# The first conditioning columns of a hybrid decoder layer, with the weights as the stationary operand

### What is the reference?

```
def reference(x, c, positions, w_ada, b_ada, norm1_g, w_in, ...):
    # D = 1024, T = 512 tokens, one layer, float32
    mod = jax.nn.silu(c) @ w_ada[layer] + b_ada[layer]          # (1, 6144)
    sh1, sc1, g1, sh2, sc2, g2 = jnp.split(mod[:, None, :], 6, axis=-1)
    h = rmsnorm(x, norm1_g[layer]) * (1.0 + sc1) + sh1          # needs sh1 and sc1
    proj = h @ w_in[layer]
    q, k, v, ga, gb, z, xbc, dt = jnp.split(proj, offsets, axis=-1)
    ...                                                         # attention and SSD side by side
    x = x + g1 * (merged @ w_out[layer])
    h2 = rmsnorm(x, norm2_g[layer]) * (1.0 + sc2) + sh2
    x = x + g2 * moe_ffn(h2, ...)
    return x
```

### What was edited?

TensorE no longer makes rows and turns them. Each 128x128 block of the weights becomes the stationary operand and the column of `silc` the moving one, so that 128 finished elements of `mod` come out as a column on 128 partitions. There are 4 x 2 x 4 x 4 = 128 such products of one column, in place of 32 products of 512 columns (64 records) and 16 turning products of one column (32 records). ScalarE's four row copies and the semaphores around them go. The columns build up in PSUM banks 0 to 3, and VectorE adds the bias once all eight units are used.

```
@@ scalar engine @@
-            for j in range(4):
-                a.wait_ge(S["mod_used"], 2 * j + 2)
-                A(acc[0:1, j, :], psum[0:1, (7, 5)[j % 2], :], ACT.Copy).then_inc(S["row_ev"], 1)
@@ tensor engine, step "mod" @@
                     if tag == 0:
                         pe.wait_ge(S["silu_c"], 1)
-                    wait(pe, S["row_ev"], tag - 1)
                     for h, u in enumerate(s["us"]):
                         raw_wait(pe, u)
                         rows = raw[u["n"] % RING].rearrange("p (k n) -> p k n", n=512)
-                        for kk in range(4):
-                            k = 4 * h + kk
-                            ins = M(psum[0:1, (7, 5)[tag % 2], :], silc[:, k:k + 1], rows[:, kk, :], start=(k == 0),
-                                    stop=(k == KD - 1))
+                        for b in range(4):
+                            for kk in range(4):
+                                k = 4 * h + kk
+                                ins = M(psum[:, b, tag:tag + 1], rows[:, kk, b * P:(b + 1) * P], silc[:, k:k + 1],
+                                        start=(k == 0), stop=(k == KD - 1))
                         ins.then_inc(S["mod_used"], 1)
-                    for j in ((tag - 1,) if tag < 3 else (2, 3)):
-                        if j < 0:
-                            continue
-                        pe.wait_ge(S["row_ev"], j + 1)
-                        for b in range(4):
-                            ins = M(psum[:, 6, 4 * j + b:4 * j + b + 1], acc[0:1, j, b * P:(b + 1) * P],
-                                    ones[0:1, 0:1], start=True, stop=True)
-                        ins.then_inc(S["mod_ps"], 1)
@@ vector engine, take_mod @@
-                    v.wait_ge(S["mod_ps"], 4)
-                    TT(shT[:, j * 4:j * 4 + 4], psum[:, 6, j * 4:j * 4 + 4], colp[:, j * 4:j * 4 + 4], ALU.add).then_inc(
+                    v.wait_ge(S["mod_used"], 8)
+                    TT(shT[:, j * 4:j * 4 + 4], psum[:, 0:4, j], colp[:, j * 4:j * 4 + 4], ALU.add).then_inc(
                         S["mod_ev"], 1)
```

More of the change, by code:

```diff
@@ L556, in sem @@
                 S[n] = ctx.enter_context(nc.semaphore(n))
-        sem("vec_line", "act_line", "pool_line", "consts", "params", "params_act", "row_ev", "x_in", "half_done", "proj_done",
-            "proj_free", "hi_done", "lo_done", "mod_used", "mod_ps", "mod_ev", "par_T", "par_ev",
+        sem("vec_line", "act_line", "pool_line", "consts", "params", "params_act", "x_in", "half_done", "proj_done",
+            "proj_free", "hi_done", "lo_done", "mod_used", "mod_ev", "par_T", "par_ev",
             "silu_c", "xr_ready", "xT_ps", "h_tmp", "h_hi", "h_lo", "small_hi", "small_lo", "dt_ps", "smallT_ps", "smallT_ev",
```

### What did one profiled run look like?

One profiled execution on the slowest core, in us unless ns is written; L12 is line 12 of the kernel. 1 busy time (PEld: TensorE's weight loads), 2 busy tenths in 40 slices (PEclk: granted clock), 3 DMA queues, 4 the chain that ended last, 5 costly groups with the idle time before them and its releaser, 6 DMA issues.

```text
span 1811.3 us, 22786 instructions
## 1 busy us (share of the span) xinstructions
PE 1567.9 (87%) x7266; PEld 1222.8 (68%) x7267; DVE 1311.6 (72%) x1672; ACT 935.7 (52%) x1152; POOL 294.3 (16%) x280
## 2 busy tenths in 40 slices
PE   6899889899898998999996679999998899999950
PEld 1676666687677676677775467877776678777730
DVE  2695856466775867867757677888886658888849
ACT  2335536433333243342522367888785658888830
POOL 2000000000100201002002522222223222222210
PEclk9899999999999999999997889999998999999975
DMA  8121121164333233221523379999997759999948
GB/s 289 49 92 66 48 74 47 62 210 159 110 100 117 73 100 118 94 70 47 196 92 117 114 255 342 372 373 359 365 368 287 268 217 376 366 350 356 360 163 360
DMA packets 108834, 361.43 MB, mean 200 GB/s; under 512 B 19932, under 2 KB 30368, under 8 KB 81856
## 3 DMA queue, kind: packets, MB, share of 16 engines
q1 hardware_dynamic: 81120, 295.20, 44.5%
q0 software_dynamic: 22688, 45.29, 6.7%
q10 hardware_dynamic: 4928, 19.78, 2.7%
HBM read 352.18 MB, written 43.66 MB: 219 GB/s over the span
## 4 chain that ended last, share of the span: by engine, by line
PE 56%; DVE 17%; DMA 15%; ACT 6%; issue 5%; ACTq 1%; SPq 0%; DVEq 0%; POOL 0%; POOLq 0%
PE psum L1493 15%; PE psum L1495 15%; PE psum L1494 14%; DMA rawm<-in_w_exp_up 8%; DMA rawm<-in_w_exp_down 4%; DVE ring L1029 2%; PE psum L859 2%; DVE ofin L1111 2%; DVE cv L2051 1%; ACT ring L951 1%; PE psum L1687 1%; PE psum L1740 1%; ACT hl L1275 1%; PE psum L1647 1%; DVE hl L1826 1%
## 5 line engine op out<-in xcount | busy, mean ns | idle before, releaser
L1029 DVE TENSOR_TENSOR ring<-rawm,ring 128x2048 fp32r<-128x2048 f32 x189 | 429.3, 2287 | 46.4 <-ACT ring L951 45.8
L951 ACT ACTIVATE ring<-rawm 128x2048 fp32r<-128x2048 f32 x189 | 362.4, 1918 | 83.7 <-DMA rawm<-in_w_exp_down 42.5
L1493 PE MATMUL psum<-ring,xT 128*128 128x512 f32 x528 | 223.1, 422 | 25.2 <-DVE ring L1029 20.3
L1826 DVE TENSOR_TENSOR hl<-raw,hl 128x2048 fp32r<-128x2048 f32 x59 | 135.0, 2292 | 113.3 <-ACT hl L1275 112.6
L1495 PE MATMUL psum<-ring,xT 128*128 128x512 f32 x528 | 210.8, 399 | 0.0
L1494 PE MATMUL psum<-ring,xT 128*128 128x512 f32 x528 | 210.0, 398 | 0.0
L1493 PE MATMUL psum<-hl,hT 128*128 128x512 f32 x416 | 170.5, 410 | 6.3 <-DVE hT L2131 3.5
L804 POOL DMA_INDIRECT y_rows<-yb,row_of x64 | 98.8, 1543 | 447.6 <-ACT yb L993 427.3
L1494 PE MATMUL psum<-hl,hT 128*128 128x512 f32 x416 | 164.9, 396 | 0.0
L1495 PE MATMUL psum<-hl,hT 128*128 128x512 f32 x416 | 164.8, 396 | 0.0
L1493 PEld LDWEIGHTS psum<-ring,xT 128*128 128x128 f32 x528 | 101.8, 193 | 52.5 <-DVE ring L1029 18.9
(11 more groups left out here) (374 smaller groups left out, 2945.4 us busy)
## 6 DMA issues: line engine op xcount, KB each, us to landing
rawm<-in_w_exp_down SPq DMA_DIRECT2D x64, 1024.0 KB, 9.6
rawm<-in_w_exp_gate SPq DMA_DIRECT2D x64, 1024.0 KB, 12.0
rawm<-in_w_exp_up SPq DMA_DIRECT2D x64, 1024.0 KB, 14.9
raw<-in_w_in SPq DMA_DIRECT2D x36, 1024.0 KB, 5.1
modraw<-in_w_ada SPq DMA_DIRECT2D x64, 256.0 KB, 2.9
ysum<-y_rows ACTq DMA_DIRECT2D x16, 1024.0 KB, 9.0
raw<-in_w_ada SPq DMA_DIRECT2D x8, 1024.0 KB, 10.1
raw<-in_w_branch_b SPq DMA_DIRECT2D x8, 1024.0 KB, 5.4
```

The lines of the kernel that those rows point to most:

```text
L951: A(ring[:, slot, 1, :], rawm[slot][:], ACT.Copy).then_inc(S["m_hi2"], 1)
L1029: TT(ring[:, slot, 0, :], rawm[slot][:], ring[:, slot, 1, :].bitcast(F32), ALU.subtract).then_inc(S["m_lo2"], 1)
L1493: M(dst, lhs(0), rhs(0), start=first, stop=False)
L1826: TT(hl[:, slot, 0, :], raw[slot][:], hl[:, slot, 1, :].bitcast(F32), ALU.subtract).then_inc(S["lo_done"], 1)
```

### How fast was the old version?

| | |
|---|---|
| time, median of 3 runs | 1826.3 us (1824.06 to 1830.0) |
| profiled execution | 1813.22 us, span 1811.3 us, granted TensorE clock 0.948 |
| TensorE matmul busy | 1567.9 us (87%) |
| TensorE weight loads busy | 1222.8 us (68%) |
| VectorE busy | 1311.6 us (72%) |
| ScalarE busy | 935.7 us (52%) |
| GpSimd busy | 294.3 us (16%) |
| chain that ended last, by engine | PE 56%; DVE 17%; DMA 15%; ACT 6%; issue 5% |
| a 1 MB unit of `w_ada` into `raw`, issue to landing | median 10.1 us |
| a 1 MB unit of `w_in` into `raw`, issue to landing | median 5.1 us |

### What was expected?

TensorE was taken to bound the stage, with a serial path behind it: 28 records at full clock and 228 x 0.215 = 49 us put step h 16 us later, so 1826.3 + 16 = 1842 us, range 1816 to 1846.

### Did it help?

The kernel now needs 0.79% more time.

| | before | after |
|---|---|---|
| time, median of 5 runs | 1826.3 us (1824.06 to 1830.0) | 1840.08 us (1837.02 to 1842.95) |
| ratio | | 1.0079, 95% interval 1.0062 to 1.0097 |
| profiled execution, span | 1813.22 us, 1811.3 us | 1837.02 us, 1835.1 us |
| granted TensorE clock by the record | 0.948 | 0.949 |

The change makes the kernel slower by 0.79% by the ratio, and by 13.8 us by the medians. The profiled execution of the kernel before is 13 us shorter than its median, and 8 us shorter than the shortest of the 13 that were timed beside the experiments; the one of after is 3 us shorter than its median. So the two spans differ by more (23.8 us) than the kernels do.

What follows compares the result with a forecast made beforehand.

Steps and rivals of the forecast that it cites:

- step h: Work that follows this early stage and its splits; forecast to start at 73 us instead of 56.5, 16 us later.
- the splits: ScalarE's high and VectorE's low splits before step h; forecast to follow their loads, the low ones ending near 49 us.
- the stage lies on the path one for one: All that follows hangs on step h, so its 16 us delay adds 16 us to 1826.3 us.
- one-column products leave the array all but idle and the clock at half: TensorE's clock falls in this stage, so a record costs 0.22 us; slower given 0.54.
- the clock would be up for the first 3 us of the stage: TensorE's first 28 records run at full clock; the clock falls some 3 us into the stage.
- The size of a record: A TensorE weight load and one moving column: 0.11 us at full clock, 0.215 us in the sum after the fall.
- What freeing ScalarE is worth: Splits no longer held by the last row copy: 6 to 7 us gained at full clock, perhaps 8 with shorter TensorE idle.
- the forecast of 1819 us: Opposite case: weight loads count as activity, TensorE's clock stays at 1.00, giving 1819 us; faster by over 0.3% given 0.34.

### Why was the prediction right?

**The outcome, and its cause.** The kernel became 13.8 us slower (1840.08 against 1826.3 us, ratio 1.0079, interval 1.0062 to 1.0097). The main cause is TensorE's clock: the products that move one column each, 256 records back to back over 54.7 us, never raised it from half to full. So each record, a weight load with its product, took 0.214 us, where the row products and their turning had taken about 33 us in all (16.9 to 50.2). Of these 21 us more, 5 stood in a wait before: step h came 6.2 us behind TensorE's last turning product, since it waited for the splits, and 1.2 us behind its last product now. That leaves the 16.3 us by which step h came later. With the same 256 weight loads and 128 moving columns in place of one, the clock rose 3 us into the stage, a record took 0.109 us, the stage 30.4 us, and the kernel 1814.78 us. With the clock raised ahead of the stage by other products, the untouched one-column products came 20 times in 2 us, and 11 times in 2 us after the clock had fallen to 0.50, while TensorE never paused. So it is the clock, and not the cost of a load with its product, that made them slow.

**That the stage lies on the path one for one: right for this change, within 2.5 us.** The prediction took every microsecond of a later step h as a microsecond of the end. Step h started 16.3 us later; the first copies of a projection result and of `wT` and the squares ahead of the expert layers came 15.1, 16.7 and 17.9 us later; the medians differ by 13.8 us, with an interval of 11 to 18. Where step h came earlier, the medians moved by more than it: 7.4 us for 3.85 with only the last row copy moved behind the splits, 11.5 us for 5.5 with 128 moving columns. No trace shows where these further 4 and 6 us come from.

**That one-column products leave the array all but idle and the clock at half: right, and it decided the sign.** The prediction read this from a fall that came less than 3 us after TensorE had stopped, and could show no long stretch of such products; it gave the case 54 in 100, about the odds that this evidence bears. The long stretch is shown by the runs: 54.7 us of one-column products without a rise, and a fall to 0.50 in windows in which TensorE was busy for 100% of the time. The Trainium skill, "TensorE: Matmul & The Clock Gate", Part 1 (The HAM clock gate), says that the default is the throttled clock and that activity releases it. The runs agree: the kernels started at half clock, and the stage with 128 moving columns rose some 3 us in. Being busy in the trace's sense was not enough to release it or to keep it.

**That the clock would be up for the first 3 us of the stage: wrong.** The prediction took the stage to start at 19.45 us at full clock, from a timeline whose window began at 20 us and a PEclk of 1.00, and let the clock fall 3 us later. No fall took place in the changed kernel, as the clock wasn't up. In fact the row products start at 16.94 us at half clock, with weight loads 0.85 us apart, and raise the clock at 19.6. The one-column products start at 16.84 us and run at half throughout. The two slips cancel: 2.6 us of earlier start against some 3 us for 28 records counted at 0.11 in place of 0.214. The end of the products was forecast for 71.5 us and came at 71.6, and step h, forecast for 73, at 72.81. The time was forecast to 2 us (1842 against 1840.08), and this was partly luck.

**The size of a record: right.** 0.11 us at full clock, read from the turning products whose weights had one row, and 0.215 at half. The run with 128 moving columns measured 0.109 with weights of 128 rows, and the changed kernel 0.214. The Trainium skill, "TensorE: Matmul & The Clock Gate", Part 2 (LDWEIGHTS), says that the time of a weight load goes by its columns and not by its rows. The traces agree: 0.11 us with one row and 0.109 with 128 rows.

**What freeing ScalarE is worth: right in mechanism, 1 to 3 us too large at step h.** The prediction put the earlier step h at 6 to 7 us at full clock, or 8 with a shorter idle gap of TensorE, which gave 1819 us. With row products kept and only the last row copy moved behind the two splits, step h started 3.85 us earlier (52.64 against 56.49 us) and the kernel took 1818.85 us, ratio 0.9960 with an interval of 0.9947 to 0.9974. With 128 moving columns it started 5.5 us earlier (50.95), and the kernel took 1814.78 us. Both times lie at the forecast of 1819 us or below it, though the stage gave less. In the changed kernel the gain is there and can't be seen: both splits were done at 68.7 us, 3 us before the products ended, so the slow products bury it.

**What the prediction's sums left out: the slow projection products behind the gap.** Before, TensorE stood still for 6.09 us ahead of step h, the clock fell to 0.50 at 53.7 us, and the first projection products ran at half for some 5 us (58.8 to 64.0). After, TensorE goes from the stage into step h with the clock at half already, and the products raise it 2.3 us after they begin (75.14 to 77.44 us). This fits the 1.2 us that are given back between step h (16.3 us later) and the first copy of a projection result (15.1 us later).

### What carries over to other kernels?

Putting the larger matrix on the stationary side of a matrix-vector product trades moving columns for weight loads. With the clock up for most of the stage the two were close here (30.4 us against 33). With one moving column TensorE stayed at half clock for 54.7 us although it never paused, and fell to it from full when the clock had been raised ahead. Equal copies of the vector as 128 moving columns took no longer than the load alone (0.109 us a record against 0.11) and turned 1840 us into 1815. Before such a trade, look whether what waits is TensorE at all: moving one copy of ScalarE behind two splits gave 0.4% with the products as they were.

### What did the runs show of the hardware that was not expected?

- The granted clock in the record was 1.00 from the start of the span, also where the engine ran at half: to 77.4 us in the changed kernel (0.214 us a record, then projection products 0.43 us apart) and to 19.6 us in the kernel before (weight loads 0.85 us apart, 0.43 after). The two kernels' mean clocks, 0.948 and 0.949, therefore hide some 58 us that the changed kernel ran longer at half clock ahead of its first rise. The Trainium skill, "TensorE: Matmul & The Clock Gate", Part 1 (HAM trace caveats), warns that the events of the clock in a trace have been seen to be unreliable and should be cross-checked. These two traces bear the warning out, by the distances above.
- The clock fell from 1.00 to 0.50 under a stream of one-column products that kept TensorE busy in every window (20, then 15, then 11 records in 2 us).
- The same row products raised the clock 2.7 us after the first of them in one kernel (16.94 to 19.6 us) and 5.4 us after it in another (17.14 to about 22.5 us), which moved the last turning products by 1.2 us, 0.2 of it from the later start.
